# Identity products on TensorE in the pauses of four RMS norms

### Which function is being tuned?

```python
def rmsnorm(x, g):
    xf = x.astype(jnp.float32)
    y = xf * lax.rsqrt(jnp.mean(xf * xf, axis=-1, keepdims=True) + EPS)
    return (y * g.astype(jnp.float32)).astype(x.dtype)
...
for l in range(DEPTH):                       # DEPTH = 2, D_MODEL = 1024
    h = rmsnorm(x, g[0]) * (1.0 + m[:, 1]) + m[:, 0]
    o = rglru_block(h, ...) if l == 0 else nsa_mix(h, ...)
    x = x + m[:, 2] * rmsnorm(o, g[1])       # norms 1 and 5 of the kernel
    h = rmsnorm(x, g[2]) * (1.0 + m[:, 4]) + m[:, 3]
    o = conv_ffn(h, ...)                     # 1024 -> 6144 -> 1024
    x = x + m[:, 5] * rmsnorm(o, g[3])       # norms 3 and 7
```

### What was edited?

A function `warm` issues plain float32 products of the identity with itself into a PSUM bank that nobody reads then. It is called at two places of `stats`: ahead of the two waits before the column sums (12, 26, 12 and 16 products for norms 1, 3, 5 and 7), and behind the spreading (38, 25 and 38 products for norms 1, 3 and 5).

```diff
+    def warm(pe, bank, products):
+        for _ in range(products):
+            pe.matmul(bank[:, 0:P], ident, ident, start=True, stop=True, skip_group_check=True)
+
     def stats(pe, n, evicted):
+        warm(pe, PC, {1: 12, 3: 26, 5: 12, 7: 16}[n])
         pe.wait_ge(*evicted)
         pe.wait_ge(sem("acc_added"), 7 * (n // 2) + 7)
         acc = sq_of(n, 0)
...
                 mm = pe.transpose(out, rst[:, c:c + 1].broadcast_to([P, P]), ident)
                 if c in (3, 7):
                     mm.then_inc(sem("rms_spread"), 1)
+            warm(pe, PA[:, 1, :], {1: 38, 3: 25, 5: 38}[n])
         else:
```

### Where does the old version spend its time?

The page is one execution under the profiler, slowest core; times in us unless marked ns, Lnnn a source line. Parts: engine busy times, 40 slices in busy tenths (PEclk is TensorE's granted clock), DMA queues, the critical chain, the costliest instruction groups (busy, mean ns, idle before and its releaser), DMA issues.

```text
span 3400.7 us, 56831 instructions
## 1 busy us (share of the span) xinstructions
PE 3132.8 (92%) x22282; PEld 2840.0 (84%) x22282; DVE 2062.5 (61%) x3765; ACT 816.3 (24%) x1379; POOL 1188.8 (35%) x803
## 2 busy tenths in 40 slices
PE   6997999999999998989777999998889999999995
PEld 4886989999999997989644666675779999999995
DVE  4676186657576576653468888701349585685775
ACT  4554131001010013011125777600131010010011
POOL 1232424434444433333004555400333444444441
PEclk8998999999999998999778999999889999999997
DMA  5222222122222123211253000075221111111112
GB/s 200 79 79 113 83 103 87 63 75 75 75 81 69 44 72 125 88 56 55 92 165 130 2 2 2 4 252 198 94 93 43 44 50 44 44 50 44 50 44 109
DMA packets 76011, 270.43 MB, mean 80 GB/s; under 512 B 8650, under 2 KB 19154, under 8 KB 72546
## 3 DMA queue, kind: packets, MB, share of 16 engines
q1 hardware_dynamic: 73794, 251.53, 21.6%
q10 hardware_dynamic: 1984, 15.62, 1.3%
HBM read 243.29 MB, written 33.10 MB: 81 GB/s over the span
## 4 chain that ended last, share of the span: by engine, by line
PE 70%; issue 15%; DVE 8%; DVEq 2%; ACT 2%; POOL 2%; DMA 1%; POOLq 1%; SPq 0%; ACTq 0%
PE PB L1843 31%; PE PA L1843 31%; DVE ring L1180 2%; POOL ring L1233 1%; PE PA L1879 1%; PE PB L1879 1%; DVE ring L1177 1%; PE PC L281 1%; DMA mt<-in_mw 1%; DMA mw<-in_mw 1%; ACT ring L1149 1%; DVEq L1181 1%; DVEq L2124 0%; PE PC L1954 0%; DVE pt L1188 0%
## 5 line engine op out<-in xcount | busy, mean ns | idle before, releaser
L1627 POOL TENSOR_TENSOR w_hi<-w_raw,misc 128x1024 fp32r<-128x1024 f32 x191 | 370.5, 1940 | 1752.5 <-PE PA L1843 707.5
L1629 POOL TENSOR_TENSOR w_lo<-w_raw,w_hi 128x1024 fp32r<-128x1024 f32 x191 | 561.1, 2937 | 27.2
L1843 PE MATMUL PA<-hB_hi,w_hi 128*128 128x348 f32 x1248 | 268.5, 323 | 0.0
L1843 PE MATMUL PA<-hB_hi,w_lo 128*128 128x348 f32 x1248 | 266.3, 322 | 0.0
L1843 PE MATMUL PA<-hB_lo,w_hi 128*128 128x348 f32 x1248 | 265.7, 321 | 0.0
L1843 PE MATMUL PB<-hB_hi,w_hi 128*128 128x348 f32 x1224 | 262.0, 322 | 0.0
L1843 PE MATMUL PB<-hB_hi,w_lo 128*128 128x348 f32 x1224 | 261.2, 322 | 0.0
L1843 PE MATMUL PB<-hB_lo,w_hi 128*128 128x348 f32 x1224 | 260.8, 321 | 0.0
L1843 PEld LDWEIGHTS PA<-hB_lo,w_hi 128*128 128x128 f32 x1248 | 211.0, 188 | 0.0
L1843 PEld LDWEIGHTS PA<-hB_hi,w_hi 128*128 128x128 f32 x1248 | 210.0, 188 | 0.4
L1843 PEld LDWEIGHTS PA<-hB_hi,w_lo 128*128 128x128 f32 x1248 | 210.1, 188 | 0.0
(11 more groups left out here) (582 smaller groups left out, 7107.8 us busy)
## 6 DMA issues: line engine op xcount, KB each, us to landing
w_raw<-in_w SPq DMA_DIRECT2D x197, 512.0 KB, 3.5
mt<-in_mw SPq DMA_DIRECT2D x48, 1024.0 KB, 5.0
pages<-in_pages SPq DMA_DIRECT2D x64, 384.0 KB, 4.2
x_dram<-X SPq DMA_DIRECT2D x12, 1032.0 KB, 3.9
X<-x_dram SPq DMA_DIRECT2D x3, 4128.0 KB, 13.5
mw<-in_mw SPq DMA_DIRECT2D x4, 2048.0 KB, 22.3
vall<-in_pages_v SPq DMA_DIRECT2D x64, 128.0 KB, 2.5
out_kvT<-kb ACTq DMA_DIRECT2D x12, 516.0 KB, 2.7
```

The lines of the kernel that those rows point to most:

```text
L1627: pool.tensor_tensor(hi, w_raw[b], zero.broadcast_to([P, 1024]), ALU.add)
L1629: pool.tensor_tensor(lo, w_raw[b], hi.bitcast(F32), ALU.subtract).then_inc(sem("w_split"), 1)
L1843: mm = pe.matmul(PS[ps][:, c, 0:width], w[:, w0:w0 + P], x[:, k, c * width:(c + 1) * width], start=(k == 0 and n == 0), stop=(k == K - 1 a ...
```

### How fast was the old version?

| what | value |
|---|---|
| median of 3 runs | 3403.19 us (3401.93 to 3405.97) |
| profiled execution: its time / its span | 3402.5 us / 3400.7 us |
| TensorE / VectorE / ScalarE / GpSimd busy | 92% / 61% / 24% / 35% |
| mean granted TensorE clock | 0.956 |
| TensorE idle before the column sums, norms 1, 3, 5, 7 | 3.3, 6.6, 3.3, 4.1 us |
| TensorE idle behind the spreading, norms 1, 3, 5 | 9.1, 6.0, 9.9 us |
| column sums, norms 1, 3, 5, 7 | 3.99, 3.97, 3.21, 3.98 us |

### What was expected?

At the norms TensorE waits for VectorE, its clock falls, and sums and first terms then run at 0.50. Gains 3.0 + 1.0 + 2.8 = 6.8 us and some 0.4 gave 3396.0 us, range 3390.5 to 3401.

### Did it help?

The edit hardly moved the run time (-0.24%).

The changed kernel took 3396.99 us (median of 13 runs, 3394.75 to 3399.83) against 3404.07 us before (13 runs beside them). The ratio is 0.9976, 95% interval 0.9969 to 0.9984, so a gain of 5.4 to 10.6 us. The profiled execution has a span of 3393.5 us against 3400.7.

The account below looks back on a forecast made before the run.

Parts of the forecast that it names:

- a step that slips in between two splits: At the norms, a step getting in between two of GpSimd's splits was to add some 0.4 us of gain.
- Price of a product, and that they fit: In the norms' pauses: some 0.23 us a product, so 38, 25, 38 take 8.9, 5.9, 8.9 in 9.1, 6.0, 9.9.
- Norm 7, 3.0 us: At norm 7, with nothing beside it, sums of 3.98 and spreading of 2.19 us roughly halve, gaining 3.0 us.
- Norm 3, 1.0 us for the spreading: At norm 3 the sums hide under VectorE's preparing of the gates; only the spreading counts, gaining 1.0 us.
- Norms 1 and 5, where the faster sums were to be lost to GpSimd's splits: At norms 1 and 5 VectorE's 64-column steps end with GpSimd's unmoved splits, so the sums' and spreading's gain is lost.
- First terms, 0.8 us in norm 1 and 1.5 in norm 5: Next projection's first terms run at full clock, gaining about 0.8 us in norm 1, 0.5 in norm 3, 1.5 in norm 5.
- The way to the other side: Clock falls at the sums; products behind the spreading, 0.43 us each, end 7, 5, 6 us late: about 3418 us; slower 0.06.

### Why the prediction came out as it did

The main cause of the gain is that the products keep TensorE's clock at full speed through the column sums, and bring it back before the first terms of the next projection. In the three traces with full products ahead of the sums, the sums took 2.15 us in eleven of twelve readings and 2.57 in the other; in the four traces without, they took 2.15 to 3.99 us, and 3.97 to 3.99 in eight of sixteen readings. The first three products of the next projection took 0.71 to 0.73 us in all nine readings with full products behind the spreading, and 1.21 us in all twelve without.

With one column per product instead of 128, and fewer products, most of the pauses was filled too, but the clock was at 0.50 in those terms and in the last norm's sums, and the kernel took 3405.1 us against 3404.8 (ratio 1.0007, 0.9997 to 1.0017). With the full products it took 3397.0 against 3404.1 (0.9976, 0.9969 to 0.9984).

The Trainium skill, "TensorE: Matmul & The Clock Gate", Part 1, says that "the default state is throttled, and activity releases the throttle". The changed kernel's trace agrees: the clock was 0.51 in norm 1's spreading, 0.81 in the first 3.3 us of the products behind it, and 1.00 in the rest of them.

The forecast was 3396.0 us, 6.8 us off the norms and 0.4 us for a step that slips in between two splits, 7.2 in all; the medians differ by 7.1. That the total fits so well is luck in part: only 4.4 us of the profiled runs' 7.2 were found at the norms. Those 4.4 are 1.41 us at norm 7 (3.0 forecast), 0.22 at norm 3 (1.5), 1.85 from the first terms of norms 1 and 5 (2.3), and 0.92 that came through GpSimd's splits there (0.4). Step by step:

- **Price of a product, and that they fit.** 0.23 us was said; twelve took 2.84 us, 0.24 each. The 38 behind the spreading were priced at 8.9 us, at full clock throughout, and took 9.35 us at norm 1 and 10.28 at norm 5, as part of them ran at half clock; the 25 of norm 3, priced at 5.9, took 6.32. All still ended about in time: the first terms began 0.25 us behind the end of the first tile's rounding at norms 1 and 3, as in the kernel before, and at norm 5 0.34 us behind it. With the group behind the spreading alone, norm 1's took 10.62 us and ended 0.1 us behind that rounding. So the pause has little room left: with GpSimd's splits moved away from norm 1, the tile came 4.4 us ahead of the products' end.
- **Norm 7, 3.0 us: mis-sized, 1.41.** "Sums and spreading roughly halve" was half right. The sums went from 3.98 to 2.57 us (2.15 with the products ahead of the sums alone); the spreading stayed at 2.20. The sums push one column through per product, and a wait of 0.6 us follows them; the clock falls in or behind them at norms 1, 3 and 7. Only norm 5's spreading ran fast (0.89 us for the last eight transposes, against 1.72), and there the clock fell right behind it, while the products behind the spreading were already running.
- **Norm 3, 1.0 us for the spreading: wrong.** It ran at 0.50 as before (1.72 us for the eight), behind 2.1 us of sums and a wait of 4.2 us for VectorE, which prepares the gates there. Its terms gained 0.22 us against the one trace before, where 0.5 was said. Against three other traces without products behind the spreading (27.39, 27.63 and 28.01 us for the stretch, 26.34 to 26.42 with them) they gained 1.0 to 1.7.
- **Norms 1 and 5, where the faster sums were to be lost to GpSimd's splits: right in the main.** In norm 1 1.84 us were saved ahead of the residual, and from the end of the last tile to the first tile's rounding 0.49 arrived (17.76 to 17.27 us); in norm 5 2.04 were saved and 0.44 arrived. With the splits held back, VectorE's 64-element steps took 0.23 us instead of 1.19 to 2.40, and norm 5's saving of 1.80 us arrived whole. The Trainium skill, "SBUF — State Buffer", section "SBUF: two separate sides", says that VectorE's instructions with two SBUF inputs and GpSimd's take a shared pair of ports in turn, as an exclusive lock; the traces agree with their 2.40 us step beside a 2.34 us split, and with the 0.23 us where no split runs.
- **First terms, 0.8 us in norm 1 and 1.5 in norm 5: right, a little too high.** With the 0.48 and 0.44 us that came through the splits, 1.07 and 1.70 us were measured, so the terms gave 0.6 and 1.3. With the products behind the spreading alone the stretches gained 1.01 and 1.15 us.
- **The way to the other side.** It was feared that the clock falls in or behind the sums and that the products behind the spreading then run at half clock throughout and end late. The clock did fall, but it came back while those products ran.

What the prediction lacked is that the clock's return isn't the same from run to run. 2.07 us of the traces' 7.2 come from the last stretches of two down projections that the change doesn't touch. They follow a wait of 4.95 us, and in the 14 readings of the seven traces taken, with and without products, they and the tiles behind them took between 38.70 and 40.00 us; both were short in the trace after and long in the trace before. That is chance of the two profiled runs, so it can't be counted as the change's gain. The Trainium skill, in the same Part 1, says that how many slow products are seen varies between runs of one kernel; the traces agree with their 1.3 us.

What stays open. The timed gain of 5.4 to 10.6 us is more than the 4.4 us found at the norms, or 4.65 against the mean of the two traces without held clock (88.00 and 88.50 us for the four norms, 83.60 after). The trace of one run per kernel doesn't settle where the remaining microsecond or more is: the stretch between norms 3 and 5 alone took 1168.7 to 1175.1 us in five of the traces. Nor do the times part the two groups: the products ahead of the sums alone gained 2.0 to 8.5 us, those behind the spreading alone -0.7 to 5.8. By the norms' stretches, one trace each, the kernels with one group gained 1.2 and 3.3 us of the 4.4; but 0.95 of the 3.3 lie at norm 7, where that group has no product, and with the products ahead of the sums alone norm 3 took 0.83 us longer than before, so chance is in both.

### What carries over to other kernels?

Where TensorE must wait for other engines, idle products can buy back the slow stretch that follows, but here full products did it and fewer, one-column ones did not, and they must end before the real operand comes; count them against the pause with part of them at half clock. Before counting the gain, look at what the next engine does with the time: a step that waits for another engine's port gives it back. And don't attribute a microsecond of a trace to a change before looking at how much an untouched stretch of the same kind differs between the two traces.

### What did the runs show of the hardware that was not expected?

- Behind eighteen one-column records (2.1 us) and a wait of 0.6 us the clock was at 0.50 in the spreading of norm 1, although 2.8 us of full products had run ahead of them. At norm 5 of the same trace it was at 0.96 in the spreading and fell only behind it, while full products were already running without a break. Norm 5: the spreading, the products behind it, and the rest of them:

```profile
core 0: us, PE busy (x) PEld busy (x) DVE busy (x) ACT busy (x) POOL busy (x), PEclk, DMA share, GB/s
...
2507.40:2508.60 1.20, 1.20 (x11) 1.20 (x12) 0.00 (x0) 0.41 (x1) 1.15 (x1) 0.96 0.59 130
2508.60:2515.00 6.40, 6.40 (x45) 6.40 (x45) 6.08 (x5) 0.67 (x2) 6.17 (x3) 0.74 0.41 141
2515.00:2518.70 3.70, 3.70 (x34) 3.51 (x32) 3.64 (x2) 0.03 (x1) 1.36 (x1) 1.00 0.28 95
```

- After the same kind of wait the clock fell and returned at other moments: the column sums of norm 1 with no products ahead took 3.99, 2.24 and 2.15 us in three traces, and those of norm 7 3.98, 3.99 and 3.02.
- A VectorE step of 64 elements took up to 2.48 us beside a split of GpSimd, and 0.23 us with the split held back. When VectorE's 1024-element step got in 0.14 us ahead of the split, the split took 3.32 us instead of 2.34 and the next VectorE step waited for it, so that a start 2.6 us earlier (425.04 against 427.66) ended 0.6 us earlier.
